# A bank of its own for the output products of a chunked recurrence, one bank for the levels of an inverse, and a semaphore for each of four early constants

### What does this kernel compute?

```python
h = rmsnorm(x, norm_w)
proj = h @ w_in
...
qkv = jax.nn.silu(causal_depthwise_conv(jnp.concatenate([gq, gk, gv], axis=-1), conv_w))
...
def step(state, xs):
    u_i, w_i, a_i, qd_i, kd_i, gl_i = xs
    v_new = u_i - jnp.einsum("bhcd,bhde->bhce", w_i, state)
    o_i = (jnp.einsum("bhcd,bhde->bhce", qd_i, state)
           + jnp.einsum("bhcs,bhse->bhce", a_i, v_new))
    state = (state * jnp.exp(gl_i)[..., None, None]
             + jnp.einsum("bhcd,bhce->bhde", kd_i, v_new))
    return state, o_i
...
o_b = diff_attention(dq, dk, dvv, alibi_slopes(DIFF_HEADS), lam)
...
mix = jnp.concatenate([o_a, o_b], axis=-1) @ w_out
return x + mix
```

### What was edited?

The output products leave the bank that they share with KS, TR and DS: OO becomes the first quarter of `ZB[1]`. All three levels of the inverse use `ZB[0]`. Three waits go: KS no longer waits for ACT's copy `o1r`, the new state no longer waits for the second output product, and the first TR of a head no longer waits for the last `oc` of the head before. KS also moves ahead of OS in PE's list, with OS's wait for `oc` between them. Each of the four early constants gets its own semaphore: DVE waits for the norm weights at its start and for the taps in front of the first tap, PE for the unit matrix, ACT for the gate weights.

```diff
--- before.py
+++ after.py
@@ -643,10 +643,11 @@
 
         bank = [ctx.enter_context(nc.psum_tensor(f"bank{i}", [P, BLK], F32)) for i in range(8)]
         PJ, TB, SQ, ZB, RB = bank[0:2], bank[2:4], bank[4], bank[5:7], bank[7]
-        KS, TR, DS, OO = (RB[:, n * P:(n + 1) * P] for n in range(4))
-
-        pre_in, const_in, late_in, keys_in, ones_set = [sem(n) for n in (
-            "pre_in", "const_in", "late_in", "keys_in", "ones_set")]
+        KS, TR, DS = (RB[:, n * P:(n + 1) * P] for n in range(3))
+        OO = ZB[1][:, 0:P]
+
+        const_in, late_in, keys_in, ones_set = [sem(n) for n in ("const_in", "late_in", "keys_in", "ones_set")]
+        nw_in, ident_in, wba_in, cw_in = [sem(n) for n in ("nw_in", "ident_in", "wba_in", "cw_in")]
         warmed, lam_exp = sem("warmed"), sem("lam_exp")
         x_in = [sem(f"x_in{u}") for u in range(4)]
         x_sq, x_eps, x_r, x_n, x_hi, x_lo = [sem(n) for n in ("x_sq", "x_eps", "x_r", "x_n", "x_hi", "x_lo")]
@@ -796,7 +797,7 @@
             return Cv[:, j % 2, :] if j < 2 * NG else Cq[:]
 
         TUZ = LEVELS
-        PRE, CONST, LATE, KEYS = 4, 4, 11, 2
+        CONST, LATE, KEYS = 4, 11, 2
         first_weight = lambda w: w_d[GROUPS_W * WEIGHTS[w][0] + WEIGHTS[w][1]]
         heads = lambda a: a.rearrange("p (h n) -> p h n", h=H)
 
@@ -951,7 +952,7 @@
 
         @block.tensor
         def _(pe):
-            pe.wait_ge(pre_in, 16 * PRE)
+            pe.wait_ge(ident_in, 16)
             pe.wait_ge(ones_set, 1)
 
             def wide(key, w, tokens, n):
@@ -1130,7 +1131,7 @@
                     if gi == 0 and v == 0:
                         pe.wait_ge(g_act, 5)
                         pe.wait_ge(g_dve, GATE_DG)
-                    T_, Z = TU[:, g % 2, 0, :, :], ZB[v % 2]
+                    T_, Z = TU[:, g % 2, 0, :, :], ZB[0]
                     for c in range(GC):
                         if v < LEVELS - 1:
                             for r in HALF:
@@ -1148,13 +1149,11 @@
                         continue
 
                     pe.wait_ge(state, (NT - 1) * h + i)
+                    pe.matmul(KS, ck(h, i), S[:], start=True, stop=True).then_inc(ks_mm, 1)
                     if i >= FIRST:
                         c = i - FIRST
                         wait(pe, oc_s, OT * h + c)
                         pe.matmul(OO, Cq[:, c * P:(c + 1) * P], S[:], start=True, stop=True).then_inc(os_mm, 1)
-
-                        pe.wait_ge(o1_sb, OT * h + c + 1)
-                    pe.matmul(KS, ck(h, i), S[:], start=True, stop=True).then_inc(ks_mm, 1)
                 elif kind == "s2":
                     h, i = a
                     g, c = divmod(i, GC)
@@ -1166,8 +1165,6 @@
                     pe.wait_ge(u_full, NG * h + g + 1)
 
                     wait(pe, vn_s, NT * h + i)
-                    if i == 0:
-                        wait(pe, oc_s, OT * h)
                     pe.matmul(TR, UF[:, g % 2, c, :], Rt[:] if i else vb[:, 0, :], start=True, stop=True)\
                         .then_inc(tr_mm, 1)
                 elif kind == "s3":
@@ -1259,8 +1256,9 @@
             def a_(out_, in_, func=ACT.Copy, **kw):
                 return nc.scalar.activation(out_, in_, func, **kw)
 
-            for dst, src in ((nwrow, norm_w.to_broadcast([P, D])), (ident[:], c_ident), (wba, wba_d), (cw[:], conv_d)):
-                act.dma_start(dst, src).then_inc(pre_in, 16)
+            for dst, src, landed_ in ((nwrow, norm_w.to_broadcast([P, D]), nw_in), (ident[:], c_ident, ident_in),
+                                      (wba, wba_d, wba_in), (cw[:], conv_d, cw_in)):
+                act.dma_start(dst, src).then_inc(landed_, 16)
             act.wait_ge(ones_set, 1)
             a_(warm[:], nhalf[:], ACT.Square).then_inc(warmed, 1)
 
@@ -1279,7 +1277,7 @@
                         a_(xTh[:, 4 * half:4 * half + 4, i * P:(i + 1) * P],
                            src[:].rearrange("p (k n) -> p k n", k=4)).then_inc(x_hi, 1)
                     if i == 0:
-                        act.wait_ge(pre_in, 16 * PRE)
+                        act.wait_ge(wba_in, 16)
                         a_(wbah, wba, scale=W_SCALE).then_inc(ba_hi, 1)
                 elif kind == "w":
                     (w,) = a
@@ -1522,7 +1520,7 @@
             dve.memset(zeros[:], 0.0)
             dve.memset(nhalf[:], -0.5)
             dve.memset(ones, 1.0).then_inc(ones_set, 1)
-            dve.wait_ge(pre_in, 16 * PRE)
+            dve.wait_ge(nw_in, 16)
 
             def lo(dst, src, scale, hi):
                 return dve.scalar_tensor_tensor(out=dst, in0=src, scalar=scale, in1=hi, op0=ALU.mult,
@@ -1663,6 +1661,8 @@
                     src, tap_w = raw[:, n % 2, t:t + cols], cw[:, t, channel, h:h + 1]
                     if m == 0:
                         dve.wait_ge(raw_ready, n + 1)
+                        if n == 0:
+                            dve.wait_ge(cw_in, 16)
 
                         if j < NG and NG * h + j >= CB:
                             of, block_of = divmod(NG * h + j - CB, NG)
@@ -1762,10 +1762,10 @@
                     if v < LEVELS - 1:
                         dve.copy_predicated(TU[:, g % 2, :, :, :],
                                             level[:, v, :, :][:, :, None, :].to_broadcast([P, 2, GC, 64]),
-                                            ZB[v % 2][:].rearrange("p (s c n) -> p s c n", s=2, c=GC)).then_inc(tu, 1)
+                                            ZB[0][:].rearrange("p (s c n) -> p s c n", s=2, c=GC)).then_inc(tu, 1)
                     else:
                         dve.tensor_copy(UF[0:64, g % 2, :, 64:P],
-                                        ZB[v % 2][0:64, 0:GC * 64].rearrange("p (c n) -> p c n", c=GC)).then_inc(tu, 1)
+                                        ZB[0][0:64, 0:GC * 64].rearrange("p (c n) -> p c n", c=GC)).then_inc(tu, 1)
                 elif kind == "s1":
                     h, i = a
                     if i == 0:
@@ -1781,9 +1781,6 @@
                     h, i = a
                     if i < NT - 1:
                         dve.wait_ge(ds_mm, (NT - 1) * h + i + 1)
-                        if i >= FIRST:
-
-                            dve.wait_ge(o2_mm, OT * h + i - FIRST + 1)
                         if i == 0:
                             wait(dve, ks_mm, (NT - 1) * h)
                             wait(dve, state, (NT - 1) * h)
```

### Where does the old version spend its time?

How to read it: one execution, slowest core, us unless ns; L and a number is a source line. 1 busy time by engine, 2 the same in 40 slices (tenths; PEclk the granted TensorE clock), 3 DMA queues, 4 the chain that set the end, 5 groups by cost and what they waited for, 6 DMA issues and landing times. The chain is left out here.

```text
span 778.3 us, 17991 instructions; the slowest of 8 cores (772.6 to 778.3 us)
## 1 busy us (share of the span) xinstructions
PE 687.8 (88%) x6997; PEld 483.9 (62%) x6997; DVE 467.7 (60%) x1137; ACT 334.2 (43%) x775; POOL 214.6 (28%) x473
## 2 busy tenths in 40 slices
PE   1898889899899989999899999999997899868786
PEld 1866565576555755796576566975674586666552
DVE  2698584466977752745776743558854643546634
ACT  3665351346536432452642433534633333363511
POOL 1321036263115515201136144011245360101010
PEclk9998999999999999999999999999998999978698
DMA  7444020423111221310001222111101331210201
GB/s 252 142 136 147 3 85 20 109 69 75 57 33 44 60 69 35 76 43 18 30 18 59 56 64 48 56 43 33 29 27 43 80 79 56 83 55 1 96 28 54
DMA packets 46082, 48.86 MB, mean 63 GB/s; under 512 B 29040, under 2 KB 33840, under 8 KB 45872
## 3 DMA queue, kind: packets, MB, share of 16 engines
q1 hardware_dynamic: 45424, 47.08, 21.3%
q10 hardware_dynamic: 576, 0.65, 0.3%
HBM read 40.60 MB, written 7.11 MB: 61 GB/s over the span
## 5 line engine op out<-in xcount | busy, mean ns | idle before, releaser
L985 PE MATMUL bank<-xTh,W 128*128 128x512 f16 (+3 forms) x944 | 284.0, 361 | 5.0 <-DVE W L1528 4.9
L985 PE MATMUL bank<-xTl,W 128*128 128x512 f16 (+3 forms) x472 | 168.8, 360 | 0.0
L985 PEld LDWEIGHTS bank<-xTh,W 128*128 128x128 f16 x944 | 92.8, 100 | 86.5 <-issue 10.7
L985 PE MATMUL bank<-W,xTh 128*128 128x128 f16 x1280 | 117.5, 221 | 0.3 <-DVE kkv L1528 0.3
L985 PE MATMUL bank<-W,xTl 128*128 128x128 f16 x640 | 112.9, 221 | 0.0
L985 PEld LDWEIGHTS bank<-W,xTh 128*128 128x128 f16 x1280 | 100.3, 99 | 7.9 <-issue 5.8
L985 PEld LDWEIGHTS bank<-xTl,W 128*128 128x128 f16 x472 | 47.0, 99 | 29.1 <-issue 1.4
L985 PEld LDWEIGHTS bank<-W,xTl 128*128 128x128 f16 x640 | 63.4, 99 | 0.0
L1999 POOL TENSOR_TENSOR TU<-TC,block 128x256 f32<-128x256 f32 x32 | 25.9, 832 | 134.7 <-PE bank L1171 130.2
L1528 DVE SCALAR_TENSOR_TENSOR W<-wst,W 128x512 f16<-128x512 f32 x60 | 43.5, 730 | 16.4 <-ACT W L1260 16.3
L1528 DVE SCALAR_TENSOR_TENSOR kkv<-bank,kkv 128x512 f16<-128x512 f32 x32 | 22.0, 689 | 43.9 <-ACT kkv L1260 43.9
(11 more groups left out here) (217 smaller groups left out, 1337.3 us busy)
## 6 DMA issues: line engine op xcount, KB each, us to landing
wst<-in_w SPq DMA_DIRECT2D x30, 512.0 KB, 3.8
SC<-in_x SPq DMA_DIRECT2D x16, 512.0 KB, 4.8
A<-g_scr SPq DMA_DIRECT2D x16, 256.0 KB, 3.7
a_scr<-A SPq DMA_DIRECT2D x16, 256.0 KB, 2.2
wst<-in_w_out SPq DMA_DIRECT2D x8, 512.0 KB, 3.8
keys<-in_c_keys SPq DMA_DIRECT2D x1, 1024.0 KB, 10.5
A<-a_scr SPq DMA_DIRECT2D x64, 8.0 KB
TC<-t_scr SPq DMA_DIRECT2D x16, 64.0 KB, 4.2
```

What stands on the lines that cost most here:

```text
L985: mm = pe.matmul(dst, lhs, rhs, start=start, stop=stop)
```

### How fast was the old version?

| | us |
|---|---|
| three runs | 785.17, 786.37, 782.17 |
| median | 785.17 |
| the profiled execution | 780.14 |
| its span, core 5 (slowest) | 778.3 |
| spans of all cores | 772.6 to 778.3 |
| PE, DVE, ACT, POOL busy in that span | 687.8, 467.7, 334.2, 214.6 |

### Did it help?

The kernel now needs 1.5% less time.

The changed kernel takes 774.02 us (median of six runs) against 785.17 before. The ratio is 0.9848 [0.9816, 0.9879], about 11.9 us less. Two of the six runs were slow, with a lower granted clock on cores of one die; such runs are left out of every ratio and every mean of spans here. Run once more on another chip, the same kernel gave 0.9864 [0.9836, 0.9892], median 772.86. The forecast was 775.8 with a range of 772.0 to 781.0. The profiled execution took 774.19, with a span of 772.4 on core 2 (before: 780.14 and 778.3, on core 5).

What follows compares the result with a forecast made beforehand. DVE was taken to bound 40 to 60 us and PE 300 to 400 us, with PE idle until 15.08. Savings of 3.9 + 3.6 + 1.9 = 9.4 us took the median 785.17 to 775.8, range 772.0 to 781.0.

Steps and rivals of the forecast that it cites:

- Start: Early constants: DVE's first normalisation starts at 9.50 instead of 13.65, no longer waiting for all four loads; 3.9 us saved.
- Rival (b): Start swallowed by second normalisation, third block's load or late constants; only middle and tail stay: 779.7 us, chance 0.10.
- The load of block 4: Issued earlier on SP's queue, at 10.8 instead of 14.96; costed at nothing, block 2's square having 0.16 us of slack.
- Middle: Recurrence, heads 0 to 2: KS no longer waits for ACT's read of OS's product in six places; 3.6 us saved.
- the 1.5 to 2.2 that I worked out from below: Heads 0 to 2: 2.2 us left if every second place is swallowed, 1.5 with later weight and gate waits.
- Rival (a): Middle swallowed by weight conversions, gates or POOL's expansions; only start and tail stay: 779.4 us, chance 0.17.
- Tail: Recurrence, head 3, before the output projection: earlier vn, state and KS save 1.9 us, bounds 1.0 and 2.0.
- rival (c): All gains kept at 4.15 + 5.1 + 2.0, plus 1.6 us from more clock near the end: 772.3 us, chance 0.08.
- Edits at nothing: Inverse levels in one bank, OO's change of bank, the next head's dropped wait on oc, the wait moved behind KS: 0.
- Rival (d): Moved waits leave PE at the lower clock through the output projection (747 to 771): 788 us, chance 0.03.
- Rival (e): The starting wait is replaced by one on a later ident or norm weight load: 782 us, chance 0.04.
- signs of being wrong: Square waiting for loads, PE's vn, gate or weight waits growing over 2 us in sum, clock falling further after 680.

Runs made afterwards that it cites:

- e4_late: The changed kernel with the eleven late constants issued behind the last row block's load; ratio 0.9827 to the kernel before, mean span 12.2 us less.
- e2: The kernel before with all of the change but the four semaphores (banks, order, three waits); ratio 0.9928, mean span 5.2 us less.
- e6: The kernel before with both bank edits, and the new order and dropped waits in head 3 alone; ratio 0.9954, mean span 3.6 us less.

### Why the prediction came out, and where it missed

The total was 9.4 forecast. Measured were 11.9 by the ratio of the slowest cores (10.7 in the repeat) and 9.7 by the mean of the spans. The three terms behind it did not all hold.

- **Start, 3.9 forecast.** The step to DVE's first normalisation held: POOL releases it, 9.99 on average against 13.81, and constants alone give 3.65. The step "everything after is released by instructions, not at an absolute time, so the 3.9 us go through" failed in part: block 13's load, behind eleven constants in SP's queue, costs 0 to 7 us per core. Rival (b) named the late constants and is true on core 2, all of it; on average it takes some 0.9 of the 3.8. The load of block 4 did cost nothing, as forecast: block 2's square did not wait in this profile. The slack was as narrow as the 0.16 us forecast: in e4_late, with the same start, that square waited 0.27, 0.44 and 1.42 us on three cores, and why its load came late there is open. By the Trainium skill's rule of ring order (DMA: Bandwidth & Descriptors, Queues, rings and completion order) the load of block 4, later on the same queue, could not delay block 2. On average the trace agrees: block 2 landed at 13.79 after the change and at 13.60 before. Block 13 behind the constants on one queue fits the same rule.
- **Middle, 3.6 forecast.** This step failed: "I know of one swallowed place in six; the next waits of the others hang on PE's own results." The part alone gave 0.8; e2 less e6 gives 5.2 - 3.6 = 1.6; the whole less constants and head 3 gives 9.7 - 3.65 - 3.6 = 2.4. So 0.8 to 2.4, about the 1.5 to 2.2 that I worked out from below and set aside. The profiles say the same: from the output of head 0's chunk 14 to that of head 2's chunk 15, with five of the six places, it takes 327.4 us on average in the five profiles with the old waits there (327.1 to 327.7) and 326.1 in the nine without (325.1 to 328.0), so 1.3 less. Of 3.3 us of waits on o1r, some 2.3 came back as waits for vn, Rt, TU and Ys, that is for ACT, DVE and POOL. Rival (a) is nearer than my forecast here.
- **Tail, 1.9 forecast.** From chunk 14's first product to the first matmul of the output projection it saved 2.07; from the last projection to that matmul, on the mean of the cores, 1.6 (60.12 to 58.49) and 2.1 in the repeat. That held. Mis-sized was what I put at nothing behind it: the clock, 1.4 us by the profiles. I had it in rival (c) as "a fifth of it may vanish, 1.6", with all of start and middle kept; it came without them. Head 3 alone gave 3.6.
- **Edits at nothing.** Banks alone: 0.1 us of mean span. Held. The wait of a head's first TR was not tried alone.
- **Rival (d), the slower clock**, did not come; the change did the reverse. **Rival (e)**, another late load in place of cw: no run shows it for the constants in the order that they have; with the norm weights last it is what happens.

So the total was met by luck: a middle that was too large by 1.2 to 2.8 us and a tail that was too small by 1.4 to 1.7 cancel. Of the signs of being wrong that the forecast named, a square that waits for its load did come, but for block 13 and not for block 2; the wait for vn grew by 0.7 and not by 2, since most of what came back stood in rows that I had not named. Two slips change nothing: the range starts at 772.0 where (c) gives 772.3, and the 31st slice of the clock also stands at eight tenths. One remainder is open: the parts measured alone add up to 8.0 (3.65 + 0.8 + 3.6) and the whole to 9.7; each is uncertain by 0.7 to 1.4 us, so no interaction is shown.

### What carries over to other kernels?

A stall taken out in the middle of an engine's in-order list is worth only what the next waits behind it don't take back: read the next wait of each place, and who it hangs on, before counting it. A stall just ahead of a dense stage can cost more than its length, since the clock of the stage behind it may hang on it, as here with 1.4 us. When an early stage is sped up, look at the queues whose loads it meets later, and put what is not needed soon behind what is.

### What was not expected of the hardware?

**A row block behind small loads.** DMA issues between 44 and 58 us, KB each, median us to landing: after, core 2,

```profile
SC<-in_x SPq DMA_DIRECT2D x4, 512.0 KB, 13.7
...
A<-in_lambda_k SPq DMA_DIRECT2D x2, 32.0 KB, 10.5
```

and the run with the late constants behind, core 2.

```profile
SC<-in_x SPq DMA_DIRECT2D x4, 512.0 KB, 4.2
```

A load of 32 KB takes 10.5 us and the 512 KB behind it 13.7, against 4.2 without. The issuing costs time too: SP spends some 0.5 us on each of the eleven, and on core 2 block 13 is issued at 51.22 behind them and at 48.60 without. The cores agree: where lambda_k takes 4.4 us (core 0) the row blocks take 5.5 and nothing waits; at 8.3 they take 10.5 and ACT waits 4.1. That the eleven loads cause the wait is shown by moving them; which of them, and why the same loads take 4 us on one core and 10 on another, is open.

**The clock at the output projection.** Three stalls of 0.51, 0.85 and 0.46 us in the 5.4 us ahead of it went with a granted clock of 0.86 in the 8 us behind; without the two on o1r it was 1.00, with the one on `oc` still there or not. That the two on o1r would do it alone is not shown. I had counted stalls at their length alone.
